# A new order of loads, table loads and warm-ups in the prologue of a two-layer RG-LRU and pooling step

## The edit

The one-hot rows come in two transfers: the 64 column rows whole, and of the row part only the 16 rows that can be one, behind a VectorE memset of the rest. The constants are issued behind x on SyncE's queue, no longer by ScalarE at the start. The first two of eight tiles of the weights of `rec 0` follow, then modulation chunks 0 and 1, then the other six tiles; their split into rounded part and rest is made in two parts as well. The bias rows wait for a piece of x. ScalarE takes the exponential of the rates and a root of a dummy value ahead of the table, so that the root's functions are loaded before the statistics. The warm-ups ahead of the first modulation chunk fall from 12 to 4. VectorE splits the embedding ahead of the one-hot copy, and norms tile 1 and each later odd tile behind the columns of its chunk. The band sums and bands are issued at step 3 of the first feed-forward instead of at the branch product.

```diff
@@ -44,6 +44,8 @@
...
 KS, KSW = 7, 7 * LB
+FIRST_TILES = 2
+REC_PARTS = [(0, FIRST_TILES * LB), (FIRST_TILES * LB, KSW)]
 TOK = (NCOL + 3) // 4
@@ -116,7 +118,7 @@
...
-    mixer = [("rec", 0)] + [("cmod", q) for q in range(CHUNKS)]
+    mixer = [("cmod", 0), ("cmod", 1), ("rec", 0)] + [("cmod", q) for q in range(2, CHUNKS)]
     for x in MIXER:
@@ -388,7 +390,8 @@
...
         x_landed = [sem(f"x_landed{k}") for k in range(KT)]
-        table_landed, const_landed, vec_landed = sem("table_landed"), sem("const_landed"), sem("vec_landed")
+        emb_landed, onehot_landed, const_landed, vec_landed = sem("emb_landed"), sem("onehot_landed"), sem("const_landed"), sem("vec_landed")
+        onehot_cleared, rec_first_landed = sem("onehot_cleared"), sem("rec_first_landed")
         bias_cleared, table_rounded, table_split = sem("bias_cleared"), sem("table_rounded"), sem("table_split")
@@ -472,10 +475,16 @@
...
             sp.dma_start(vec[:, :], a["vec"]).then_inc(vec_landed, 16)
-            sp.dma_start(emb_raw[:, :, :], a["emb"]).then_inc(table_landed, 16)
-            sp.dma_start(onehot_raw[:, :, :], a["onehot"]).then_inc(table_landed, 16)
+            sp.dma_start(emb_raw[:, :, :], a["emb"]).then_inc(emb_landed, 16)
+            sp.dma_start(onehot_raw[:, 1, :], a["onehot"][:, 1, :]).then_inc(onehot_landed, 16)
+            sp.wait_ge(onehot_cleared, 1)
+            sp.dma_start(onehot_raw[0:GRID_H, 0, :], a["onehot"][0:GRID_H, 0, :]).then_inc(onehot_landed, 16)
             for k in range(KT):
                 sp.dma_start(h[:, k, :], a["x_slots"][:, k, :]).then_inc(x_landed[k], 16)
+            sp.dma_start(const[:, :], a["const"]).then_inc(const_landed, 16)
+            slot, size = RING_SLOTS[ITEM["rec", 0]][0], FIRST_TILES * LB
+            sp.dma_start(ring[:, slot, 0:size].rearrange("p (k n) -> p k n", k=FIRST_TILES),
+                         a["l0_w_in"][0:FIRST_TILES * P, D:D + LB].rearrange("(k p) n -> p k n", p=P)).then_inc(rec_first_landed, 16)
             for i, x in enumerate(ITEMS):
@@ -483,8 +492,10 @@
...
                 src, k = source(x)
+                first = FIRST_TILES if x == ("rec", 0) else 0
                 size = k * src.shape[2]
-                sp.dma_start(slot_of(slot)[:, 0:size].rearrange("p (k n) -> p k n", k=k), src).then_inc(landed[slot], 16)
+                sp.dma_start(slot_of(slot)[:, first * src.shape[2]:size].rearrange("p (k n) -> p k n", k=k - first), src[:, first:, :]
+                             ).then_inc(landed[slot], 16)
@@ -602,9 +613,12 @@
...
             def recurrent(n, j, tiles=range(KT)):
-                w = weights(pe, ("rec", n))
                 parts = ring_split[:, RING_SLOTS[ITEM["rec", n]][0], :]
-                pe.wait_ge(rec_split, n + 1)
+                if n == 0 and tiles[0] < FIRST_TILES:
+                    pe.wait_ge(rec_split, 1)
+                else:
+                    w = weights(pe, ("rec", n))
+                    pe.wait_ge(rec_split, n + 2)
@@ -851,7 +865,7 @@
...
             spread_rstd()
-            warm_up(ident, PAUSE, bank[bank_of(("pos", 6, 0))])
+            warm_up(ident, SHORT_PAUSE, bank[bank_of(("pos", 6, 0))])
@@ -899,23 +913,24 @@
...
-            act.dma_start(const[:, :], a["const"]).then_inc(const_landed, 16)
             act.wait_ge(vec_landed, 16)
...
             act.activation(cond_rows[:, :, 4], vec[:, V_C:V_C + KT], ACT.Silu).then_inc(cond_placed, 1)
-            act.wait_ge(table_landed, 32)
+            act.wait_ge(lam_abs, 1)
+            act.activation(rates[:, 1, :], rates[:, 0, :], ACT.Exp, scale=-1.0).then_inc(lam_exp, 1)
+            act.wait_ge(eps_ready, 1)
+            act.activation(small[:, 20:21], eps, ACT.Sqrt)
+            act.wait_ge(emb_landed, 16)
             act.activation(emb[0:P // 2, :, :], emb_raw[:, :, :], ACT.Copy).then_inc(table_rounded, 1)
+            act.wait_ge(onehot_landed, 32)
             for part in range(2):
                 act.activation(onehot[P // 2:, part, :], onehot_raw[:, part, :], ACT.Copy).then_inc(onehot_lower, 1)
-            act.wait_ge(lam_abs, 1)
-            act.activation(rates[:, 1, :], rates[:, 0, :], ACT.Exp, scale=-1.0).then_inc(lam_exp, 1)
             for k in range(KT):
...
                 act.activation(squares[:, k % 4, :], h[:, k, :], ACT.Square, scale=D ** -0.5).then_inc(squared, 1)
-            act.wait_ge(eps_ready, 1)
             src = take(act, ("stat",))
@@ -934,13 +949,13 @@
...
-            def split_rec(n):
-
-                slot, count, _ = RING_SLOTS[ITEM["rec", n]]
-                act.wait_ge(landed[slot], 16 * count)
-                act.activation(ring_split[:, slot, KT * LB:KT * LB + KSW], ring[:, slot, 0:KSW], ACT.Copy).then_inc(rec_hi, 1)
-
-            split_rec(0)
+            def split_rec(n, part=(0, KSW)):
+
+                (slot, count, _), (c0, c1) = RING_SLOTS[ITEM["rec", n]], part
+                act.wait_ge(*((rec_first_landed, 16) if part == REC_PARTS[0] else (landed[slot], 16 * count)))
+                act.activation(ring_split[:, slot, KT * LB + c0:KT * LB + c1], ring[:, slot, c0:c1], ACT.Copy).then_inc(rec_hi, 1)
+
+            split_rec(0, REC_PARTS[0])
             for j, (t0, t1) in enumerate(TOKENS):
@@ -951,6 +966,8 @@
...
                                    bias=cols[:, k:k + 1]).then_inc(h_ready, 1)
+                if q == 0:
+                    split_rec(0, REC_PARTS[1])
             split_rec(1)
@@ -1162,6 +1179,7 @@
...
+            dve.memset(onehot_raw[:, 0, :], 0.0).then_inc(onehot_cleared, 1)
             dve.memset(bias_gain[:, :, :], 0.0).then_inc(bias_cleared, 1)
@@ -1170,12 +1188,13 @@
...
             dve.tensor_tensor(rates[:, 0, :], rates[:, 2, :], lam, ALU.max).then_inc(lam_abs, 1)
-            dve.wait_ge(table_landed, 32)
+            dve.wait_ge(emb_landed, 16)
+            dve.wait_ge(table_rounded, 1)
+            dve.tensor_tensor(emb[P // 2:, :, :], emb_raw[:, :, :], emb[0:P // 2, :, :].bitcast(F32), ALU.subtract).then_inc(table_split, 1)
+            dve.wait_ge(onehot_landed, 32)
             for part in range(2):
...
-            dve.wait_ge(table_rounded, 1)
-            dve.tensor_tensor(emb[P // 2:, :, :], emb_raw[:, :, :], emb[0:P // 2, :, :].bitcast(F32), ALU.subtract).then_inc(table_split, 1)
             for k in range(KT):
@@ -1225,11 +1244,11 @@
...
-            def split_rec(n):
-
-                slot = RING_SLOTS[ITEM["rec", n]][0]
-                dve.wait_ge(rec_hi, n + 1)
-                dve.tensor_tensor(ring_split[:, slot, 0:KSW], ring[:, slot, 0:KSW], ring_split[:, slot, KT * LB:KT * LB + KSW].bitcast(F32),
+            def split_rec(n, part=(0, KSW)):
+
+                slot, (c0, c1) = RING_SLOTS[ITEM["rec", n]][0], part
+                dve.wait_ge(rec_hi, 1 if part == REC_PARTS[0] else n + 2)
+                dve.tensor_tensor(ring_split[:, slot, c0:c1], ring[:, slot, c0:c1], ring_split[:, slot, KT * LB + c0:KT * LB + c1].bitcast(F32),
                                   ALU.subtract).then_inc(rec_split, 1)
@@ -1306,28 +1325,36 @@
...
-            split_rec(0)
-            for j in range(4):
-                taken(dve, ("rstd", j))
-            norm_slots(0)
-            norm_slots(1)
-            for q in range(CHUNKS):
-                chunk_rows(q)
-                if q:
-                    norm_slots(2 * q + 1)
+            def chunk_cols(q):
                 unit = ("cols", q)
...
                 taken(dve, unit)
+
+            def shift_slots(k):
+
+                dve.wait_ge(h_ready, k + 1)
+                link(dve.tensor_scalar(h[:, k, :], h[:, k, :], cols[:, KT + k:KT + k + 1], cols[:, k:k + 1], ALU.mult, ALU.add))
+                dve.tensor_tensor(h_lo[:, k, :], h[:, k, :], h_hi[:, k, :].bitcast(F32), ALU.subtract).then_inc(low_ready, 1)
+
+            split_rec(0, REC_PARTS[0])
+            for j in range(4):
+                taken(dve, ("rstd", j))
+            norm_slots(0)
+            chunk_rows(0)
+            chunk_cols(0)
+            norm_slots(1)
+            for q in range(CHUNKS):
+                for k in range(2 * q, min(2 * q + 2, KS)):
+                    shift_slots(k)
                 if q + 1 < CHUNKS:
+                    chunk_rows(q + 1)
                     norm_slots(2 * q + 2)
-                for k in (2 * q, 2 * q + 1):
-                    if k < KS:
-
-                        dve.wait_ge(h_ready, k + 1)
-                        link(dve.tensor_scalar(h[:, k, :], h[:, k, :], cols[:, KT + k:KT + k + 1], cols[:, k:k + 1], ALU.mult, ALU.add))
-                        dve.tensor_tensor(h_lo[:, k, :], h[:, k, :], h_hi[:, k, :].bitcast(F32), ALU.subtract).then_inc(low_ready, 1)
+                    if q == 0:
+                        split_rec(0, REC_PARTS[1])
+                    chunk_cols(q + 1)
+                    norm_slots(2 * q + 3)
@@ -1609,6 +1636,7 @@
...
             pool.wait_ge(bias_cleared, 1)
+            pool.wait_ge(x_landed[KT - 4], 16)
             for j in range(4):
@@ -1629,8 +1657,8 @@
...
```

(2 more changed lines are left out.)

## What the kernel has to compute

```
y_prompt = x_prompt;  y_sample = x_sample + grid_pos_emb        # row and column embedding
layer(x):
    sh1, sc1, g1, sh2, sc2, g2 = split(silu(cond) @ mod_w + mod_b, 6)
    h = rms_norm(x, mix_pre_g) * (1 + sc1) + sh1
    layer 0: z = h @ w_in; gate, rec = split(z); u = conv4(rec)
             r, i = sigmoid(u @ wa + ba), sigmoid(u @ wx + bx)   # two directions, 4 blocks of 256
             a = exp(-8 r softplus(-lam)); b = sqrt(1 - a*a) * (i * u)
             y = ((scan forward + scan backward) * gelu(gate)) @ w_out
    layer 1: y = ((centred window means, windows 2, 4, 8, 16) - h) @ pool_w, + pool_b, * pool_scale
    x = x + g1 * rms_norm(y, mix_post_g)
    h = rms_norm(x, ffn_pre_g) * (1 + sc2) + sh2
    x = x + g2 * rms_norm((silu(h @ w_gate) * (h @ w_up)) @ w_out, ffn_post_g)
```

## The kernel as it stood

| | |
|---|---|
| device time, median of 3 | 601.86 us |
| profiled execution | 601.22 us, its span 599.4 us (core 7, the slowest) |
| spans of the 8 cores | 592.8 to 599.4 us |
| mean granted TensorE clock of the cores | 0.971 to 0.980 |
| busy, PE / DVE / ACT | 94% / 67% / 51% |
| chain that ended last | PE 80%, DMA 10%, DVE 5%, ACT 3% |
| moved by DMA | 159.22 MB, mean 266 GB/s |
| DMA share at 72 to 100 us, 100 to 150, 150 to 200, 200 to 230 | 0.83, 1.00, 0.98, 0.83 |
| PE busy in the same stretches | 28.00 of 28, 50.00 of 50, 50.00 of 50, 28.11 of 30 us |
| DMA share at 260 to 300 us, 300 to 400 | 0.99, 0.69 |

### Profiler output for the unedited kernel

How to read it: one execution, slowest core, us unless ns; L and a number is a source line. 1 busy time by engine, 2 the same in 40 slices (tenths; PEclk the granted TensorE clock), 3 DMA queues, 4 the chain that set the end, 5 groups by cost and what they waited for, 6 DMA issues and landing times.

```text
span 599.4 us, 11400 instructions; the slowest of 8 cores (592.8 to 599.4 us)
## 1 busy us (share of the span) xinstructions
PE 563.3 (94%) x4852; PEld 450.8 (75%) x4852; DVE 403.1 (67%) x616; ACT 304.2 (51%) x473; POOL 15.2 (3%) x33
## 2 busy tenths in 40 slices
PE   4889999999999997998769999999997999999997
PEld 4479877786888886893358878896766787889675
DVE  3878663447876985959477676556767876755664
ACT  4633310473285086681456557535653767643554
POOL 1150000000000000000000000000000000000000
PEclk9879999999999998999969999999998999999999
DMA  8999879999999699999993875589759178655931
GB/s 215 322 338 335 289 232 329 320 346 342 307 327 325 198 307 337 337 335 313 331 302 112 299 242 200 212 246 336 262 166 331 67 270 285 219 213 164 334 136 44
DMA packets 49154, 159.22 MB, mean 266 GB/s; under 512 B 1780, under 2 KB 11380, under 8 KB 42384
## 3 DMA queue, kind: packets, MB, share of 16 engines
q1 hardware_dynamic: 48320, 155.85, 78.6%
q0 software_dynamic: 640, 2.41, 1.2%
q10 hardware_dynamic: 144, 0.24, 0.1%
HBM read 157.82 MB, written 0.66 MB: 264 GB/s over the span
## 4 chain that ended last, share of the span: by engine, by line
PE 80%; DMA 10%; DVE 5%; ACT 3%; SPq 1%; issue 1%; DVEq 0%; ACTq 0%
PE bank L600 15%; PE bank L602 14%; PE bank L601 14%; PE bank L659 10%; PE bank L777 6%; PE bank L560 5%; DMA ring<-in_l_ffn_w_in 4%; PE bank L643 3%; PE bank L792 3%; DMA h<-in_x_slots 3%; DMA ring<-in_gate_w 3%; PE bank L671 3%; PE bank L615 2%; PE bank L541 1%; PE bank L501 1%
## 5 line engine op out<-in xcount | busy, mean ns | idle before, releaser
L1472 DVE TENSOR_TENSOR w_lo<-ring,w_hi 128x1024 fp32r<-128x1024 f32 x100 | 120.8, 1224 | 55.2 <-ACT w_hi L1033 54.3
L1033 ACT ACTIVATE w_hi<-ring 128x1024 fp32r<-128x1024 f32 x100 | 104.7, 1060 | 66.4 <-PE bank L602 38.2
L659 PEld LDWEIGHTS bank<-u,ring 128*128 128x128 f32 x512 | 66.7, 193 | 6.5 <-DMA ring<-in_gate_w 4.0
L659 PE MATMUL bank<-u,ring 128*128 128x146 f32 (+1 forms) x512 | 67.7, 295 | 3.1 <-DMA ring<-in_gate_w 3.1
L600 PE MATMUL bank<-w_hi,hT_hi 128*128 128x512 f32 x160 | 64.6, 404 | 0.6 <-DVE hT_lo L1487 0.6
L601 PE MATMUL bank<-w_hi,hT_lo 128*128 128x512 f32 x160 | 63.7, 398 | 0.0
L602 PE MATMUL bank<-w_lo,hT_hi 128*128 128x512 f32 x160 | 63.6, 398 | 0.0
L600 PE MATMUL bank<-h_hi,ring_split 128*128 128x350 f32 x168 | 58.8, 350 | 0.9 <-DVE h_lo L1330 0.9
L601 PE MATMUL bank<-h_hi,ring_split 128*128 128x350 f32 x168 | 54.3, 323 | 0.0
L602 PE MATMUL bank<-h_lo,ring_split 128*128 128x350 f32 x168 | 54.2, 323 | 0.0
L991 ACT ACTIVATE lru<-bank,vec 128x146 f32<-128x146 f32 (+1 forms) x128 | 37.8, 417 | 18.6 <-DVE mixed L1306 9.8
(11 more groups left out here) (192 smaller groups left out, 897.6 us busy)
## 6 DMA issues: line engine op xcount, KB each, us to landing
ring<-in_l_mod_w SPq DMA_DIRECT2D x20, 2048.0 KB, 16.8
ring<-in_l_ffn_w_in SPq DMA_DIRECT2D x16, 2048.0 KB, 15.3
ring<-in_gate_w SPq DMA_DIRECT2D x8, 2048.0 KB, 14.8
ring<-in_l_ffn_w_out SPq DMA_DIRECT2D x8, 2048.0 KB, 14.4
ring<-in_first_mod_w SPq DMA_DIRECT2D x4, 2048.0 KB, 25.8
extra<-in_l_ffn_w_in SPq DMA_DIRECT2D x4, 2048.0 KB, 10.1
h<-in_x_slots SPq DMA_DIRECT2D x8, 525.0 KB, 14.7
ring<-in_l_w_in SPq DMA_DIRECT2D x4, 1024.0 KB, 15.4
```

The costliest lines, as they stand in the source:

```text
L659: last = pe.matmul(out[:, v * size:(v + 1) * size], w[:, i, x, k, :], u[:, n % 2, k, c0:c0 + size], start=k == 0, stop=k == 1)
L1033: act.activation(w_hi[:, i % NSPLIT, 0:n], src, ACT.Copy).then_inc(hi_ready, 1)
L1472: dve.tensor_tensor(w_lo[:, i % NSPLIT, 0:n], src, w_hi[:, i % NSPLIT, 0:n].bitcast(F32), ALU.subtract).then_inc(lo_ready, 1)
```

## Measured

The edit saved 1.0% of the run time.

| | before | after |
|---|---|---|
| device time, median (lowest to highest) of 4 runs | 601.66 us (600.32 to 603.82) | 595.13 us (594.84 to 597.04) |
| ratio, 95% interval | | 0.9895 (0.9859 to 0.9931) |
| profiled execution | 601.22 us | 595.27 us |
| spans of the 8 cores | 592.8 to 599.4 us | 589.0 to 593.5 us |
| mean granted clock of the cores | 0.971 to 0.980 | 0.977 to 0.988 |

Every ratio here leaves disturbed runs out; the medians of the experiments contain them. Rows of before are those of core 7, so core 7 of after is shown too, though core 4 is now the slowest.

The account below looks back on a forecast made before the run. The prediction took the kernel, where the change acts, as bound first by arrival of x, then by a chain through TensorE. 601.9 us less 4.7 (prologue) and 2.5 (bands) gave about 594.7 us, range 591.5 to 598.7 us.

Parts of the forecast that it names:

- the prologue term: Ahead of the first modulation chunk: x, table load and warm-ups sum to 5.7 us, less 1 us for the clock: 4.7 us.
- x lands 1.6 us earlier: At the end of x: 0.55 MB fewer bytes up to there, at 343 GB/s, take 1.6 us off.
- The table load leaves the chain, 1.3 us: On ScalarE after the statistics: the root-table load of 1.28 us leaves the chain, 1.3 us gained.
- Eight warm-ups less, 2.8 us: Ahead of the first modulation chunk: four warm-ups for twelve take away two thirds of 4.27 us, 2.8 us.
- 1 us taken back by the clock: At the first chunk: shorter warm-ups put it in the stretch of granted clock 0.57, 25 to 33.5 us; 1 us lost.
- should still be there: At the first chunk: only 0.26 MB of recurrent weights stand ahead, so its weights should not be late.
- can move up by these 4.7 us: Behind the prologue: mixer and weight queue both move up 4.7 us, the queue idling some 5 us near 75 and before 214 us.
- The bands, 2.5 us: At the wait for feed-forward weights: 1 MB of band sums and bands moved out is 3 us at 330 GB/s, counted 2.5.
- The strongest way to the other side: First chunks and recurrent products: half clock to about 46 us costs some 8 us, kernel near 603 us; slower, chance 0.03.

## Looking back

### Why the forecast time came true, and where its steps missed

The forecast was 594.7 us against 595.13 measured, by two gains: 4.7 us from the prologue and 2.5 us from band tables moved out of a full weight queue. The main cause of the outcome is these two, each shown by itself on a chip at full clock: with the whole change but for the bands the kernel took 0.9953 of the time before (0.9938 to 0.9968), 2.8 us less, and with the bands alone 0.9969 (0.9947 to 0.9991), 1.9 us less. Together the change gave 0.9895 (0.9859 to 0.9931), 6.3 us. So the sum is nearly right and its terms are not: the prologue term was some 2 us too large, and the sum of the two parts measured alone, 4.7 us, is less than the 7.2 us forecast. That the median lies within 0.5 us of the forecast is in part luck, since the interval of the whole change alone spans 4.1 to 8.5 us.

- **x lands 1.6 us earlier.** Held, with a little over: the last additions to x start at 23.04 us instead of 24.82 on core 7, and the injection rows, which VectorE makes behind them, 1.8 us earlier in the mean of the cores.
- **The table load leaves the chain, 1.3 us.** Mis-sized: it brought about 0.3 us, the 2.1 us at the reciprocal less the 1.8 us by which the injection rows moved. The root does start 2.95 us earlier in the mean (1.7 or so from x, 1.3 from the load), but the reciprocal behind it only 2.1 us: VectorE still builds the injection rows, and on core 7 the root's result lay idle for 0.96 us. On core 0 of the kernel before, the chain already ran through these rows (end 29.62 us) and not through the load, whose root ended at 29.59 us. Some 0.45 us of 1.3 were there to be had on core 7, and next to nothing on core 0. The load takes 1.28 us in the trace. The Trainium skill, "ScalarE: Activation LUTs", under "What ACT_TABLE_LOAD costs", gives about 1,283 ns, which agrees, and about 1,380 ns of drain with it, which this trace does not show: the root started 1.30 us after the load did (28.58 and 29.88 us on core 7 of the kernel before), and the measurement decides.
- **Eight warm-ups less, 2.8 us, with 1 us taken back by the clock.** Right together: from the reciprocal to the first chunk 4.7 instead of 7.0 us in the mean, 2.3 us gained there; then the first chunk itself took 2.46 us instead of 1.95, 0.5 us lost. The price of the clock differs by core: 3.44 us on core 0, where the granted clock was 0.50 (1.2 GHz) from 30 to 34 us, and 1.96 us on core 7, where it was 1.00 (2.4 GHz). Why the two differ is open: TensorE had been busy for only 1.30 and 1.07 of the 4 us from 22 to 26 us. With twelve warm-ups the first chunk took 1.95 us on every core.
- **The chunks' weights "should still be there", and the mixer "can move up by these 4.7 us".** This step failed in part. The weights were there for the first chunk, and the queue did fill its idle time (its DMA share from 72 to 100 us rose from 0.83 to 1.00 on core 7). But the lead was 4.4 us at the start of the first chunk in the mean, 3.8 at the second, 3.1 at the third and 2.7 at the first gates. The step down to 3.8 is the clock in the first chunk, which the forecast had taken off. The next 0.7 us it had not: five of eight cores wait for the third chunk's weights, up to 2.0 us, 0.6 us in the mean of all eight. The transfer order was argued for the first chunk alone, but ahead of the third stand nearly all the bytes that stood there before, only 0.2 MB less. The three cores that began the first chunk latest do not wait; on the latest core the first gates won 3.7 us. With 0.66 MB more put ahead of the third chunk, it started at 51.7 instead of 47.9 us and the first gates at 112.1 us, 2.3 us later than in the kernel before; the kernel took 0.9984 of the time before, which leaves 1 us of the 6.3. Twelve warm-ups in place of four cost 2.0 us at the first chunk and 0.8 us at the third. The other way round, with four warm-ups and the early table load in the old order of loads, the first chunk started only 1.75 us earlier, because seven of eight cores then waited for its weights, 1.14 us in the mean of all eight: the new order is what lets the shorter chain be used.
- **The bands, 2.5 us.** Right in cause and nearly in size: alone 1.9 us (0.5 to 3.2 by its interval). The first feed-forward weights landed 2.1 us earlier in the mean with them alone, though against a trace of another chip, on which the kernel before takes 1.1 us longer. The Trainium skill, "DMA: Bandwidth & Descriptors", under "Issuing engines are not separate DMA queues", says that transfers started by SyncE, ScalarE and GpSimd run on the same 16 DMA engines and interleave; the run agrees, since GpSimd's bands delayed SyncE's weights.
- **The strongest way to the other side**, a half clock up to 46 us, did not come: the clock was back at 1.00 by 38 us on core 0 and by 30 us on core 7.

The two gains meet in one place. Behind the gates the kernel waits for the feed-forward weights on every core, and that wait ended 4.6 us earlier in the mean, where the first gates had won 2.7 us, and 5.9 us earlier on the latest core, where they had won 3.7. Either way about 2 us come on top of the lead at the gates, which is what the bands brought alone. The whole span also won 5.9 us in these two executions. Which of the two parts the slowest core needs differs from execution to execution, so the split of 2.8 and 1.9 us holds for the time of the kernel, not for each core.

### What to carry to other kernels

Where transfers come in one order through one queue, add up the bytes ahead of every consumer, not of the first alone: a step that no longer waits for engines may wait for its place in the queue, and the lead is cut there. Where the slowest core is the measure, look at the latest core beside the mean: here the cores that began the first chunk latest did not wait. Before taking an instruction out of the chain, look at what else its consumer's engine has queued; on some cores another branch is already the later one. A gain that comes from relieving a queue exists only where the queue ends the wait: on a chip with a lower TensorE clock the same edit gave nothing.

### What was not expected of the hardware

- The same kernel before took 601.66 us on one chip and 642.89 us on another, with mean granted clocks of 0.87 to 0.90 there; from 300 to 310 us all eight cores were granted 0.81 to 0.85. There the bands moved alone gave a ratio of 0.9993 (0.9956 to 1.0029).
- About where six tiles of the recurrent weights pass, in rows of 1 KB, the rate was 184 GB/s from 34 to 38 us (up to 212 on other cores) with a DMA share of 0.81, between stretches of 366 and 369 GB/s. Which of these bytes are the tiles is an estimate from the order of the queue. In the kernel before, x had landed at 24.8 us and all eight tiles at 29.1 us, and the rate was 356 GB/s from 26 to 30 us. Why the later place is slower was not tried.
- With 0.66 MB more ahead of the third chunk, its 64 small matmuls took 2.28 to 3.96 us instead of 1.95 after waits of 2.5 to 6.1 us. After a wait of 2.0 us they took 2.08 us on one core of the changed kernel, and 3.80 us on one core of another run, on the chip with the lower clock. Behind the longest wait the granted clock was 0.50 from 51 to 55 us. So a wait of TensorE in the prologue can cost more than its own length.
